# Hybrid decoder step on one core: the sample recurrence moved beside prompt attention, V pages moved to POOL's queue, matmul loops of sample attention reordered

## Chip, cores and metric

The kernel runs on 1 core of one Trainium2 chip, as one program. The metric is device time in microseconds, lower is better. The engines are named PE (TensorE, matmuls), DVE (VectorE), ACT (ScalarE), POOL (GpSimd) and SP (SyncE, which issues transfers).

## What is computed

One inference step of one decoder layer over 1024 prompt tokens (one sequence) and 8 sample sequences of 4 new tokens each, which attend to 1024 past keys held in a paged cache (8 pages of 128). All data is float32. The parts that matter here:

```python
proj = rmsnorm(x) @ w_in          # q, k, v for 4 heads, and the inputs of an RWKV group
# prompt: differential attention, causal, two softmaxes a head
wgt = p[:, :, 0] - lam * p[:, :, 1];  o = wgt @ v
# sample: the same over 1024 past keys out of cache pages plus 4 new ones
# RWKV-7 state, per sample sequence, 4 steps one after another:
sa = einsum('bhvk,bhk->bhv', s, -kk_t)
s  = s*w_t + sa[..., None]*(kk_t*a_t) + v_t[..., None]*k_t
y  = einsum('bhvk,bhk->bhv', s, r_t)
```

Outputs of both groups go through w_o, a gated convolutional FFN and a per-layer embedding (the "back half").

## The kernel before

The program is a row of blocks. In each block every engine has its own instruction stream, ordered by semaphores, and a barrier of all engines closes it (`kit.retire()`). The blocks around the change are, in order: the prompt's RWKV scan, `states.load` (the sample states' vectors and matrices into SBUF), `attend_prompt`, `attend_sample`, `states.unload` (the recurrence's results out) and `rwkv_finish`. The back half follows.

**The recurrence.** `SampleStates.recur` (L1637 records all of its instructions) advances all 64 states (8 sequences, 8 heads) on POOL: 4 steps of 19 `tensor_tensor` instructions on tiles up to 128x2048, each waiting on a semaphore for the one before. It reads and writes only the tiles `rs_*` in SBUF. `attend_sample` is handed it as `beside`, and POOL runs it there once it has filled the query tile.

**attend_prompt.** 4 heads of 8 units; a unit is a block of 128 queries against its causal keys, 128 to 1024 of them. Stages of a unit run with lags, written out by hand in `run_units`. PE: `score` (L532, L536) at lag 0, `turn` (transposes, L561) at lag 2, `values` (L572) at lag 3. DVE: `peak` (reduction of the scores in PSUM, L595, and the one-element scaling L598) for both softmaxes, then `weight` of the unit before: reciprocal (L604), L606, then the combination of the two softmaxes in two instructions, L610 (scaling, SBUF to SBUF) and L614 (multiply and add, two SBUF inputs), the second waiting for the first. In the last four units of a head DVE also makes one low part of the next head's q or k each (`low`, L585 and L588, two SBUF inputs); four such stand ahead of the first unit. ACT: exponentials (L657), copies out of PSUM, the high parts (`high`, L631). SP loads the next head's q and k (`ap_dup`) once the last unit of the head before has been evacuated and stored. POOL has nothing to do.

**attend_sample.** One round for each of 8 sequences, two buffers. PE's order is front(0), front(1), back(0), front(2), back(1), and so on. `front` multiplies the placed queries (`as_qb`, 32 columns a head: head h writes PSUM partitions 32h to 32h+31) with eight K pages (L803, two halves of 512 keys), the new keys (L806) and adds a mask (L808). DVE reduces the scores (L840), scales (L842), ACT takes the exponential (L890), DVE makes the combination weights (L845, L847, L852). `back` transposes (L777), DVE copies (L860, L861), and PE sums the values over 8 pages and the new ones (L791), again 32 PSUM partitions a head. In both loops the head is the inner index. DVE copies the round's queries (L837) as the first instruction of its front. SP issues the K pages (L724), ACT issues the V pages:

```python
act.wait_ge(S["summed"], i * 2 + b - 1)
pages(act, i * 2 + b, b, vp, a["v_pool"], v_in)     # 8 transfers of 256 KB, the page number read from the table
step(i * 2 + b, b, False)                           # the exponential
```

The line numbers of the profile are those of this file.

Of the kernel before, what the change touches and what calls it, by code (L numbers as in the profile page):

```python
# [13 lines left out]
ds = bass.ds  # L14

P = 128
# [430 lines left out]
def attend_prompt(kit, proj, oT, ident, identb, causal, neg_lam):  # L447
# [17 lines left out]
    head_out = [kit.sem(f"ap_head_out{b}") for b in range(2)]  # L465
    SCALE = DH ** -0.5
    with ExitStack() as ctx:
# [17 lines left out]
        early = lambda j, u, n: isinstance(j, int) and j * 2 * NQ + u < n  # L485

# [195 lines left out]
def attend_sample(kit, a, proj, oT, ident, identb, neg_lam_rows, beside):  # L682
# [14 lines left out]
    beside_done = kit.sem("as_beside_done")  # L697
    with ExitStack() as ctx:
# [47 lines left out]
        @block.gpsimd  # L746
        def _(pool):
            nc.gpsimd.memset(qd[:], 0.0).then_inc(S["q_zeroed"], 1)
            nc.gpsimd.memset(wT[:], 0.0).then_inc(S["w_zeroed"], 1)
            pool.wait_ge(S["small_in"], 16 * 5)  # L750
            pool.wait_ge(S["q_zeroed"], 1)
            pool.wait_ge(S["w_zeroed"], 1)
            for c in range(2):
                rows = slice(c * DH, (c + 1) * DH)
                for h in range(HEADS):
                    nc.gpsimd.tensor_copy(qd[rows, :, h, c * NT:(c + 1) * NT],
                                          qkv[rows, 0, h, :].rearrange("p (n t) -> p n t", t=NT))\
                        .then_inc(S["q_placed"], 1)
            pool.wait_ge(S["q_placed"], 2 * HEADS)

            beside(pool, beside_done)

        @block.tensor
        def _(pe):
# [6 lines left out]
            def back(n, b, turn, first):  # L771
# [13 lines left out]
                for j in range(PAGES + 1):  # L785
                    for h in range(HEADS):
                        if j < PAGES:
                            v, w = vp[:, b, j, h * P:(h + 1) * P], wT[:, b, j, h, :]
                        else:
                            v, w = vnew[:, h, :], wT[0:NS, b, j, h, :]  # L790
                        last = nc.tensor.matmul(pv[32 * h:32 * h + 32, 0:P], w, v, start=(j == 0), stop=(j == PAGES),  # L791
                                                skip_group_check=True)
                last.then_inc(S["summed"], 1)

            def front(n, b, turn, first):
# [4 lines left out]
                rows = lambda h: slice(32 * h, 32 * h + 32)  # L800
                for half in range(2):
                    for h in range(HEADS):
                        nc.tensor.matmul(sc[rows(h), half * 512:(half + 1) * 512], qb[:, b, h, :],  # L803
                                         kT[:, b, half * 4:half * 4 + 4, h, :], start=True, stop=True)
                for h in range(HEADS):
                    nc.tensor.matmul(sc[rows(h), 1024:W], qb[:, b, h, :], qkv[:, 1, h, :],  # L806
                                     start=True, stop=False, skip_group_check=True)
# [22 lines left out]
        def _(dve):  # L830
            dve.wait_ge(S["w_zeroed"], 1)
            dve.wait_ge(S["q_placed"], 2 * HEADS)
# [3 lines left out]
            def front(n, b, first):  # L836
                nc.vector.tensor_copy(qb[:, b], qd[:, ds(n, 1)].rearrange("p a h c -> p (a h) c"))\  # L837
                    .then_inc(S["q_picked"], 1)
# [46 lines left out]
        def _(act):  # L885
# [6 lines left out]
            act.wait_ge(S["table_in"], 16)  # L892
            pages(act, 0, 0, vp, a["v_pool"], v_in)
            pages(act, 1, 1, vp, a["v_pool"], v_in)
            step(0, 0, True)
            step(1, 1, True)
            with act.Fori(1, NB // 2) as i:
                for b in range(2):
                    act.wait_ge(S["summed"], i * 2 + b - 1)
                    pages(act, i * 2 + b, b, vp, a["v_pool"], v_in)  # L900
# [1652 lines left out]
def build(nc, a, o):  # L2553

    with ExitStack() as top:
# [79 lines left out]
        with ExitStack() as ctx:  # L2635
# [26 lines left out]
            attend_prompt(kit, proj, oT, ident[:], identb[:], causal[:], lam[:, 4:5])  # L2662
            kit.retire()
            attend_sample(kit, a, proj, oT, ident[:], identb[:], lam[:, 5:6], states.recur)
# [158 lines left out]
```

## Time and profile before

| | us |
|---|---|
| median of 3 runs | 2508.26 |
| lowest, highest | 2507.79, 2513.48 |
| the profiled execution: its time | 2507.79 |
| the profiled execution: its span, first to last instruction | 2506.1 |
| PE, DVE, ACT, POOL busy in the span | 2014.2, 1182.2, 833.4, 507.7 |
| PE's mean granted clock | 0.88 of full speed |

The profile is of one execution. Times in it are microseconds from the start of the span; a duration is an instruction's from its issue to its end, so that it includes what the instruction itself waits for inside its engine. A granted clock of 1.00 is 2.4 GHz, 0.50 is 1.2 GHz.

### The profile page before, as it was taken

Reading aid. Unit: us, or ns where it says so; the run is one execution under the profiler, and the core shown is the slowest. Engines: PE = TensorE matmul, PEld = TensorE weight load, DVE = VectorE, ACT = ScalarE, POOL = GpSimd, SP = SyncE. Lnnn points to the kernel's source line nnn. Section 1 sums busy time; section 2 is a strip of 40 time slices with the busy share of each in tenths; the row PEclk is TensorE's granted clock in tenths of the full one; section 3 lists DMA queues with packets and bytes.
Section 4 is the critical chain, followed back from the end, with each engine's and each line's share of the span. In section 5 each row is a group of like instructions: output and inputs, shape, how many; then the busy total and the mean of one; then the engine's idle time right before and its main releaser. Section 6 shows DMA issues by size and latency. Waiting matters only on the chain. (4 is left out here: it accounts for less than half of the span.)

```text
span 2506.1 us, 35811 instructions
## 1 busy us (share of the span) xinstructions
PE 2014.2 (80%) x13340; PEld 1911.7 (76%) x13340; DVE 1182.2 (47%) x1960; ACT 833.4 (33%) x1408; POOL 507.7 (20%) x606
## 2 busy tenths in 40 slices
PE   1999973449999993663563669899999998999997
PEld 1999972338989893553342569899999998999997
DVE  5001016646455523764331147665555566445475
ACT  3111114214333322552000146433333334434454
POOL 0000002443232120002994202211111110011022
PEclk9999995669999955886566589999999999999998
DMA  2222223010000005224762044211111113455433
GB/s 100 94 87 97 90 88 108 35 44 1 0 0 0 0 0 116 51 66 144 257 185 90 35 180 138 80 45 50 44 50 43 51 43 123 137 161 166 137 124 122
DMA packets 75720, 211.88 MB, mean 85 GB/s; under 512 B 11507, under 2 KB 17571, under 8 KB 75315
## 3 DMA queue, kind: packets, MB, share of 16 engines
q1 hardware_dynamic: 55986, 156.30, 20.1%
q0 software_dynamic: 8224, 31.81, 3.4%
q10 hardware_dynamic: 11392, 22.20, 2.8%
q8 instruction: 75, 1.23, 0.2%
q14 instruction: 43, 0.34, 0.0%
HBM read 179.04 MB, written 31.24 MB: 84 GB/s over the span
## 5 line engine op out<-in xcount | busy, mean ns | idle before, releaser
L1994 PE MATMUL bh_acc<-Mh,bh_wh 128*128 128x352 f32 x2016 | 658.9, 327 | 34.1 <-DVE bh_wl L2264 28.5
L1994 PE MATMUL bh_acc<-Ml,bh_wh 128*128 128x352 f32 x2016 | 651.9, 323 | 0.0
L1994 PE MATMUL bh_acc<-Mh,bh_wl 128*128 128x352 f32 x2016 | 651.8, 323 | 0.0
L1994 PEld LDWEIGHTS bh_acc<-Mh,bh_wh 128*128 128x128 f32 x2016 | 382.9, 190 | 36.8 <-DVE bh_wl L2264 29.8
L1994 PEld LDWEIGHTS bh_acc<-Ml,bh_wh 128*128 128x128 f32 x2016 | 383.6, 190 | 0.0
L1994 PEld LDWEIGHTS bh_acc<-Mh,bh_wl 128*128 128x128 f32 x2016 | 382.4, 190 | 0.0
L2264 DVE TENSOR_TENSOR bh_wl<-bh_raw,bh_wh 128x1024 fp32r<-128x1024 f32 x170 | 201.1, 1184 | 168.2 <-ACT bh_wh L2069 168.1
L403 PE MATMUL in_acc<-Hh,in_wh 128*128 128x352 f32 x624 | 202.2, 324 | 24.5 <-DVE in_wl L386 24.5
L2069 ACT ACTIVATE bh_wh<-bh_raw 128x1024 fp32r<-128x1024 f32 x170 | 174.0, 1024 | 119.4 <-PE bh_acc L1994 106.6
L403 PE MATMUL in_acc<-Hl,in_wh 128*128 128x352 f32 x624 | 200.7, 322 | 0.0
L403 PE MATMUL in_acc<-Hh,in_wl 128*128 128x352 f32 x624 | 200.5, 321 | 0.0
L2304 DVE TENSOR_TENSOR cv_u<-bh_acc,ffn_r 128x352 f32<-128x352 f32 x132 | 67.8, 513 | 191.9 <-PE bh_acc L1994 189.9
L386 DVE TENSOR_TENSOR in_wl<-in_raw,in_wh 128x1024 fp32r<-128x1024 f32 x26 | 31.8, 1225 | 251.1 <-ACT in_wh L374 251.1
L403 PEld LDWEIGHTS in_acc<-Hh,in_wh 128*128 128x128 f32 x624 | 117.6, 188 | 24.6 <-DVE in_wl L386 24.6
L532 PE MATMUL ap_sc<-ap_kh,ap_qs 128*128 128x512 f32 (+3 forms) x96 | 46.0, 480 | 91.9 <-DVE ap_kl L588 47.6
L403 PEld LDWEIGHTS in_acc<-Hl,in_wh 128*128 128x128 f32 x624 | 117.8, 189 | 0.0
L403 PEld LDWEIGHTS in_acc<-Hh,in_wl 128*128 128x128 f32 x624 | 117.5, 188 | 0.0
L288 ACT ACTIVATE in_out<-in_acc 128x1056 f32<-128x1056 f32 x26 | 27.4, 1053 | 250.9 <-PE in_acc L403 250.9
L2113 ACT ACTIVATE cv_v<-cv_u,par 128x352 f32<-128x352 f32 (+1 forms) x66 | 45.3, 686 | 175.5 <-DVE cv_u L2304 76.9
L532 PEld LDWEIGHTS ap_sc<-ap_kh,ap_qs 128*128 128x128 f32 x96 | 23.4, 243 | 98.2 <-issue 48.3
L2113 ACT ACTIVATE cv_g<-cv_u,par 128x352 f32<-128x352 f32 (+1 forms) x66 | 45.3, 686 | 119.7 <-DVE cv_u L2304 73.7
L1304 PE MATMUL rt_q<-rt_wz,rt_ubd 128*128 128x128 f32 (+1 forms) x640 | 81.5, 280 | 4.1 <-DVE rt_ubd L1373 3.4
(327 smaller groups left out, 3450.3 us busy)
## 6 DMA issues: line engine op xcount, KB each, us to landing
bh_raw<-dram_w_down SPq DMA_DIRECT2D x48, 512.0 KB, 3.6
bh_raw<-dram_w_up SPq DMA_DIRECT2D x44, 512.0 KB, 3.6
as_vp<-dram_v_pool ACTq DMA_DIRECT2D x64, 256.0 KB, 3.2
as_kT<-dram_k_pool SPq DMA_DIRECT2D x64, 256.0 KB, 3.6
dram_projT<-in_out POOLq DMA_DIRECT2D x26, 528.0 KB, 3.0
in_raw<-dram_w_in SPq DMA_DIRECT2D x26, 512.0 KB, 3.6
bh_raw<-dram_w_o SPq DMA_DIRECT2D x24, 512.0 KB, 3.7
bh_raw<-dram_w_gate SPq DMA_DIRECT2D x24, 512.0 KB, 3.7
```

Source lines behind the costliest of these rows:

```text
L288: self.nc.scalar.activation(self.out[:, b], self.acc[:, b, :, 0:self.parts[0][1]], ACT.Copy).then_inc(self.drained, 1)
L386: nc.vector.tensor_tensor(wl[:, buf], raw[:, buf], wh[:, buf].bitcast(F32), ALU.subtract).then_inc(residued, 1)
L403: last = nc.tensor.matmul(acc[:, b, n, 0:size], w[:, buf, k, :], x[:, u * kt + k, at:at + size], start=(u == 0 and k == 0 and q == 0), sto ...
L532: last = nc.tensor.matmul(sc[:, c, at:at + n], qs[:, hb, c, i * P:(i + 1) * P], k[:, hb, c, at:at + n], start=(k is kh), stop=(k is kl and ...
L1304: last = mm(q0[b][:, p, 0:w], ubd[:, b, p, :], side(src[:, b, p])[:, 0:w], start=True, stop=True)
L1994: ins = mm(out, w(k), x, start=first and k == 0 and q == 0, stop=last and k == len(xs) - 1 and q == 2)
L2069: nc.scalar.activation(whs[b][:, 0:n], raws[b][:, 0:n], ACT.Copy).then_inc(rounded, 1)
L2113: nc.scalar.activation(conv_of(m, t), u[m % 2][:, cols(t)], ACT.Identity, bias=tap("cb", m), scale=tap("cw0", m)).then_inc(tap0, 1)
L2264: nc.vector.tensor_tensor(wls[b][:, 0:n], raws[b][:, 0:n], whs[b][:, 0:n].bitcast(F32), ALU.subtract).then_inc(residued, 1)
L2304: ins = nc.vector.tensor_tensor(z[:, 2 + at:2 + at + w], src[:, 0:w], R1[:, at:at + w], ALU.mult)
```

## The change

`attend_prompt` is handed the recurrence and gets a POOL stream that runs it; `attend_sample` no longer has it. In `attend_sample` POOL now copies each round's queries (`pick`) and issues the V pages, in the place of DVE's copy and ACT's issues. In `front` and in the value sum of `back` the head becomes the outer index, so that all instructions of one head follow one another.

```diff
--- before.py
+++ after.py
@@ -444,7 +444,7 @@
         step(HEADS // 2, u)
 
 
-def attend_prompt(kit, proj, oT, ident, identb, causal, neg_lam):
+def attend_prompt(kit, proj, oT, ident, identb, causal, neg_lam, beside):
 
 
 
@@ -463,6 +463,7 @@
              "w_first", "weighted", "turned", "kept", "summed", "evacuated", "high", "low")
     S = {n: kit.sem("ap_" + n) for n in names}
     head_out = [kit.sem(f"ap_head_out{b}") for b in range(2)]
+    beside_done = kit.sem("ap_beside_done")
     SCALE = DH ** -0.5
     with ExitStack() as ctx:
         dup = kit.sb(ctx, "ap_dup", [P, 2, 2, SEQ])
@@ -483,6 +484,10 @@
         unit = lambda j, u: j * (2 * NQ) + u
         head_of = lambda j, u: j * 2 + u // NQ
         early = lambda j, u, n: isinstance(j, int) and j * 2 * NQ + u < n
+
+        @block.gpsimd
+        def _(pool):
+            beside(pool, beside_done)
 
         @block.sync
         def _(sp):
@@ -679,7 +684,7 @@
             run_units(act, ((keep_v, 0), (exponential, 0), (keep, 2), (leave, 3), (split, 0)))
 
 
-def attend_sample(kit, a, proj, oT, ident, identb, neg_lam_rows, beside):
+def attend_sample(kit, a, proj, oT, ident, identb, neg_lam_rows):
 
 
 
@@ -694,7 +699,6 @@
     S = {n: kit.sem("as_" + n) for n in names}
     k_in = [kit.sem(f"as_k_in{b}") for b in range(2)]
     v_in = [kit.sem(f"as_v_in{b}") for b in range(2)]
-    beside_done = kit.sem("as_beside_done")
     with ExitStack() as ctx:
         table = kit.sb(ctx, "as_table", [1, NB * PAGES], I32)
         qkv = kit.sb(ctx, "as_qkv", [P, 3, HEADS, NS])
@@ -758,7 +762,21 @@
                         .then_inc(S["q_placed"], 1)
             pool.wait_ge(S["q_placed"], 2 * HEADS)
 
-            beside(pool, beside_done)
+            def pick(n, b, first):
+                if not first:
+                    pool.wait_ge(S["scored"], n - 1)
+                nc.gpsimd.tensor_copy(qb[:, b], qd[:, ds(n, 1)].rearrange("p a h c -> p (a h) c"))\
+                    .then_inc(S["q_picked"], 1)
+            pick(0, 0, True)
+            pick(1, 1, True)
+            pool.wait_ge(S["table_in"], 16)
+            pages(pool, 0, 0, vp, a["v_pool"], v_in)
+            pages(pool, 1, 1, vp, a["v_pool"], v_in)
+            with pool.Fori(1, NB // 2) as i:
+                for b in range(2):
+                    pick(i * 2 + b, b, False)
+                    pool.wait_ge(S["summed"], i * 2 + b - 1)
+                    pages(pool, i * 2 + b, b, vp, a["v_pool"], v_in)
 
         @block.tensor
         def _(pe):
@@ -782,14 +800,13 @@
                 pe.wait_ge(S["kept"], n + 1)
                 if not first:
                     pe.wait_ge(S["evacuated"], n)
-                for j in range(PAGES + 1):
-                    for h in range(HEADS):
+                for h in range(HEADS):
+                    for j in range(PAGES + 1):
                         if j < PAGES:
                             v, w = vp[:, b, j, h * P:(h + 1) * P], wT[:, b, j, h, :]
                         else:
                             v, w = vnew[:, h, :], wT[0:NS, b, j, h, :]
-                        last = nc.tensor.matmul(pv[32 * h:32 * h + 32, 0:P], w, v, start=(j == 0), stop=(j == PAGES),
-                                                skip_group_check=True)
+                        last = nc.tensor.matmul(pv[32 * h:32 * h + 32, 0:P], w, v, start=(j == 0), stop=(j == PAGES))
                 last.then_inc(S["summed"], 1)
 
             def front(n, b, turn, first):
@@ -797,14 +814,13 @@
                 pe.wait_ge(S["q_picked"], n + 1)
                 if not (isinstance(n, int) and n == 0):
                     pe.wait_ge(S["exped"], n)
-                rows = lambda h: slice(32 * h, 32 * h + 32)
-                for half in range(2):
-                    for h in range(HEADS):
-                        nc.tensor.matmul(sc[rows(h), half * 512:(half + 1) * 512], qb[:, b, h, :],
-                                         kT[:, b, half * 4:half * 4 + 4, h, :], start=True, stop=True)
                 for h in range(HEADS):
-                    nc.tensor.matmul(sc[rows(h), 1024:W], qb[:, b, h, :], qkv[:, 1, h, :],
-                                     start=True, stop=False, skip_group_check=True)
+                    rows = slice(32 * h, 32 * h + 32)
+                    for half in range(2):
+                        last = nc.tensor.matmul(sc[rows, half * 512:(half + 1) * 512], qb[:, b, h, :],
+                                                kT[:, b, half * 4:half * 4 + 4, h, :], start=True, stop=True)
+                    last = nc.tensor.matmul(sc[rows, 1024:W], qb[:, b, h, :], qkv[:, 1, h, :],
+                                            start=True, stop=False, skip_group_check=True)
                 nc.tensor.matmul(sc[:, 1024:W], identb, mask[:, ds(n * NS, NS)], start=False, stop=True,
                                  skip_group_check=True).then_inc(S["scored"], 1)
 
@@ -829,13 +845,10 @@
         @block.vector
         def _(dve):
             dve.wait_ge(S["w_zeroed"], 1)
-            dve.wait_ge(S["q_placed"], 2 * HEADS)
             dve.wait_ge(S["v_turned"], 1)
             nc.vector.tensor_copy(vnew[:].rearrange("p h c -> p (h c)"), vps[0:NS, :]).then_inc(S["v_kept"], 1)
 
             def front(n, b, first):
-                nc.vector.tensor_copy(qb[:, b], qd[:, ds(n, 1)].rearrange("p a h c -> p (a h) c"))\
-                    .then_inc(S["q_picked"], 1)
                 dve.wait_ge(S["scored"], n + 1)
                 nc.vector.tensor_reduce(small[:, b, 0:1], sc[:, 0:W], AX, ALU.max).then_inc(S["peaked"], 1)
                 dve.wait_ge(S["peaked"], n + 1)
@@ -889,15 +902,10 @@
                     act.wait_ge(S["turned"], n - 1)
                 nc.scalar.activation(pexp[:, b, :], sc[:, 0:W], ACT.Exp, bias=small[:, b, 1:2], scale=SCALE,
                                      accum_out=small[:, b, 2:3]).then_inc(S["exped"], 1)
-            act.wait_ge(S["table_in"], 16)
-            pages(act, 0, 0, vp, a["v_pool"], v_in)
-            pages(act, 1, 1, vp, a["v_pool"], v_in)
             step(0, 0, True)
             step(1, 1, True)
             with act.Fori(1, NB // 2) as i:
                 for b in range(2):
-                    act.wait_ge(S["summed"], i * 2 + b - 1)
-                    pages(act, i * 2 + b, b, vp, a["v_pool"], v_in)
                     step(i * 2 + b, b, False)
 
 NPAIR = 4
@@ -2659,9 +2667,9 @@
                 rwkv_scan(kit, NR, BK, ELC, Y, o["wkv_prompt"])
             states = SampleStates(kit, ctx)
             states.load(kit, a["wkv"], o["sd"])
-            attend_prompt(kit, proj, oT, ident[:], identb[:], causal[:], lam[:, 4:5])
+            attend_prompt(kit, proj, oT, ident[:], identb[:], causal[:], lam[:, 4:5], states.recur)
             kit.retire()
-            attend_sample(kit, a, proj, oT, ident[:], identb[:], lam[:, 5:6], states.recur)
+            attend_sample(kit, a, proj, oT, ident[:], identb[:], lam[:, 5:6])
             states.unload(kit, o, ident[:], Y)
             kit.retire()
             rwkv_finish(kit, a, spill, epsc[:, 1:2], param, Y, ident[:], blockcol[:])
```

## Rows read from the trace of the kernel before

**Rows 1.** The page's part 4: the chain that ended last, by line.
```profile
PE bh_acc L1994 35%; DVE bh_wl L2264 1%; DVE ffn_g L2272 1%; DVE mixed L2286 1%; DVE Ml L2348 1%; PE bh_wide L1972 0%; DVE Ml L2359 0%; ACT bh_wh L2069 0%; PE bh_tot L1959 0%; DVE mixed L2364 0%; ACT ffn_g L2079 0%; DVE Ml L2354 0%; DVE ffn_g L2469 0%; DVE cv_u L2304 0%; DVE Ml L2291 0%
```

**Rows 2.** Stages: stretch, length, busy of each engine (instructions), clock, DMA share, GB/s.
```profile
961.70:1170.00 208.30, 121.15 (x720) 102.41 (x720) 128.20 (x276) 100.52 (x217) 0.00 (x0) 0.77 0.31 74
...
1188.30:1319.80 131.50, 83.33 (x920) 56.54 (x920) 48.75 (x70) 9.85 (x16) 126.95 (x59) 0.61 0.68 217
```

**Rows 3.** Timelines of POOL and SP, sample attention: start, duration, instruction.
```profile
1176.58 4.49 POOL L1637 TENSOR_TENSOR rs_tmp<-rs_st,rs_vec 128x2048 f32<-128x2048 f32 x1
...
1321.60 0.39 SPq L743 DMA_DIRECT2D dram_oT<-as_out  x1
...
1343.64 0.24 POOL L1637 TENSOR_TENSOR rs_y<-rs_tmp 128x32 f32<-128x32 f32 x1
```

**Rows 4.** Groups on POOL, 1170 to 1345: count, busy, mean ns, idle before.
```profile
L1637 POOL TENSOR_TENSOR rs_tmp<-rs_tmp 128x1024 f32<-128x1024 f32 (+4 forms) x40 | 40.5, 1011 | 3.1
L1637 POOL TENSOR_TENSOR rs_tmp<-rs_st,rs_vec 128x2048 f32<-128x2048 f32 x8 | 36.1, 4511 | 0.6
```

**Rows 5.** Timelines of POOL and DVE in the preparation stage, 522 to 530.
```profile
522.57 2.86 POOL L1142 TENSOR_TENSOR BK<-rp_ta,rp_te 128x1024 f32<-128x1024 f32 x1 [9.85 <-DVE rp_ta L1116]
525.33 3.42 POOL L1144 TENSOR_TENSOR BK<-Km,rp_te 128x1024 f32<-128x1024 f32 x1
...
523.21 3.34 DVE L1120 TENSOR_TENSOR rp_tq<-rp_tq,Km 128x1056 f32<-128x1056 f32 x1
526.48 3.36 DVE L1122 SCALAR_TENSOR_TENSOR NR<-rp_tk,rp_te 128x1024 f32<-128x1024 f32 x1
```

**Rows 6.** Timeline of DVE in a sample round, the recurrence running on POOL.
```profile
1192.26 1.26 DVE L840 TENSOR_REDUCE as_small<-as_sc 128x1 f32<-128x1056 f32 x1 [11.11 <-PE as_sc L808]
1193.55 0.15 DVE L842 TENSOR_SCALAR as_small<-as_small 128x1 f32<-128x1 f32 x1
...
1195.45 4.24 DVE L852 TENSOR_SCALAR as_combs<-as_comb,as_small 128x16 f32<-128x16 f32 x1
```

**Rows 7.** Prompt attention, DVE by line: count, ns min/median/max, first and last start.
```profile
L595 DVE TENSOR_REDUCE ap_small<-ap_sc x64: 280/754/1221, 981.1 to 1153.2; 128x1 f32<-128x128 f32 x8, 128x1 f32<-128x256 f32 x8, 128x1 f32<-128x384 f32 x8, 128x1 f32<-128x512 f32 x8
...
L585 DVE TENSOR_TENSOR ap_qs<-ap_dup,ap_qs x10: 1219/1222/1224, 975.3 to 1145.1; 64x1024 fp32r<-64x1024 f32 x10
...
L610 DVE TENSOR_SCALAR ap_wgt<-ap_pexp,ap_small x32: 276/512/746, 984.6 to 1158.1; 128x128 f32<-128x128 f32 x4, 128x256 f32<-128x256 f32 x4, 128x384 f32<-128x384 f32 x4, 128x512 f32<-128x512 f32 x4
...
L614 DVE SCALAR_TENSOR_TENSOR ap_wgt<-ap_pexp,ap_small,ap_wgt x32: 350/818/1285, 985.0 to 1159.0; 128x128 f32<-128x128 f32 x4, 128x256 f32<-128x256 f32 x4, 128x384 f32<-128x384 f32 x4, 128x512 f32<-128x512 f32 x4
```

**Rows 8.** Waits, 961 to 1170: waiter <- awaited: us, times, longest.
```profile
DVE ap_qs L585 <- ACT ap_qs L631: 37.8, 4, 15.2
DVE ap_small L595 <- PE ap_sc L536: 26.2, 23, 3.5
```

**Rows 9.** Timeline of sample rounds, all engines, 1188 to 1262.
```profile
1188.33 3.64 PE L803 MATMUL as_sc<-as_kT,as_qb 128*32 128x512 f32 x16 [12.18 <-DMA as_kT<-dram_k_pool]
...
1230.75 8.53 ACTq L724 DMA_DIRECT2D as_vp<-dram_v_pool  x8
...
1237.14 0.21 PE L808 MATMUL as_sc<-as_mask,identb 128*128 128x32 bf16 x1
...
1241.94 3.64 PE L791 MATMUL as_pv<-as_vp,as_wT 128*32 128x128 f32 x64 [2.51 <-issue]
...
1261.80 0.15 PEld L791 LDWEIGHTS as_pv<-as_vnew,as_wT 32*32 32x32 f32 x8 [0.20 <-issue]
```

**Rows 10.** Timeline, prompt's end; stages at L1572's transposes (PE, PEld, clock, DMA).
```profile
1162.52 3.51 PE L572 MATMUL ap_pv<-ap_wT,ap_vt 128*128 128x128 f32 x30
...
536.00:538.00 2.00, 2.00 (x13) 1.45 (x11) 0.56 0.00 0
538.00:540.00 2.00, 1.12 (x11) 0.75 (x8) 1.00 0.00 0
```

**Rows 11.** POOL's transfers of the first projection: count, ns min/median/max, first and last start.
```profile
L293 POOL DMA_DIRECT2D dram_projT<-in_out x26: 532/532/706, 74.8 to 361.3; - x26
```

## The prediction, made before the changed kernel was run

> **What bounds the kernel now.** I read the page first. The chain that ended last runs through TensorE in the back half (L1994, 35% of the span) [rows 1], behind the attention stages. These end in barriers of all engines and nothing of the back half starts before, so what they gain or lose moves the end one for one. The table of stages then gives the two blocks concerned: prompt attention, where POOL is idle, and the sample rounds, eight in 131.5 us or 16.4 us each, where POOL works 127 us and TensorE's mean clock is 0.61 [rows 2]. POOL's timeline shows why: its recurrence runs from 1176.58 to 1343.88 us, while the sample attention's last store is issued at 1321.60 and is done by about 1324 [rows 3]. So some 20 us of the block are a tail in which only POOL works. The recurrence is 76 instructions, 161 us busy and 167.3 us of wall [rows 3, 4].
>
> **Part one, the recurrence moves under prompt attention.** In the sample block it hid beneath 131 us of attention and cost the tail; that tail goes: -20.2 us (1344.3 less 1324.1). In its new place it needs 167 us inside a block of 208 us, so by length it fits. The price is what it does to VectorE. The timelines of the preparation stage show VectorE and POOL taking turns: a POOL product from 522.57 to 525.43, a VectorE product issued at 523.21 that ends at 526.55 (3.34 us; a product of about this width, L585 in [rows 7], takes 1.22), the next POOL product then to 528.75, the next VectorE one to 529.84 [rows 5]. An instruction of one engine waits for the whole instruction of the other, and the one already waiting goes first. Which VectorE instructions wait: in the sample block the one-element scaling L842 takes 0.15 us beside POOL, but the 16-column scaling L852 takes 4.24 us, and the reduction out of PSUM, L840, keeps its 1.26 us [rows 6]. In prompt attention that means three kinds [rows 7]: L610 (SBUF to SBUF, same form as L852), L614 (two SBUF inputs, as in [rows 5]), and the splits L585 and L588 (two SBUF inputs). There are 32, 32 and 20 of them, four of the splits ahead of the first unit and four in each head.
>
> Price of one wait. A VectorE instruction that arrives at a random moment waits half the length of the POOL instruction in progress, weighted by length: 20 of 4.5 us, 8 of 3.62 and 40 that halve from 2.3 to 0.3 us [rows 4] give 1.7 us. One right behind another waits a full POOL instruction: 161.6/76 = 2.1 us by plain mean, 2.8 when weighted by the long one in front of it; I take 2.5. So a unit (one block of 128 queries) pays 1.7 + 2.5 = 4.2 us, and one with a split 2.5 more. How many units? POOL starts with the block at 961.7; the first split comes at 975.3 and the first reduction at 981.1, from where a unit takes 5.5 us of before ((1153.2 - 981.1)/31) [rows 7]. Each VectorE instruction of these kinds holds POOL up by its own length, about 35 us in all, so the recurrence lasts 167 + 35 = 202 us. Of these 19 pass ahead of the units, and the four opening splits add 1.7 + 3 x 2.5 = 9.2. The other 174 us hold 17 units of 10.1 us: 5.5 + 4.2 + half a split (1.25), less 0.85 absorbed, below. Gross: 9.2 + 17 x 4.2 + 8 x 2.5 = 101 us. VectorE paces the big units, but has slack: it waits 26.2 us in 23 pieces for scores, and (37.8 - 15.2)/3 = 7.5 us in each later head for ScalarE's split [rows 8]. I count 10 us of the first and 5 of the second as absorbed; not all of it, as the split waits for a load that SyncE issues only when the head before has left, and so comes later as well. Net +86 us. Bounds: only one wait a unit and nothing behind it, 17 x 1.7 + 9 less 15, +23; every one of the 46 waits at 2.8, less 15, +114. The new block lasts about 294 us, longer than the recurrence, so nothing waits for the recurrence at its end. The wait on POOL's own semaphore delays only POOL.
>
> **Part two, head outermost in the two matmul loops.** Each of the four heads writes its own 32 PSUM partitions. In the order of before, four heads follow one another: 16 instructions of 1.06 us finish in 3.64 us, so four ran at once; for the values 64 in 3.64 us [rows 9]. The new order issues one head's instructions behind each other on the same 32 columns. The 16 stand in four sets of four, (3.64 - 0.2 of tail)/4 = 0.86 us each at clock 0.50; one alone streams as long as its set, so 16 take 13.7 us at 0.50 and 6.84 at 1.00. With new keys and mask a front is 7.5 us at full clock. Values: full-width 128-column matmuls in a row took 3.51/30 = 0.117 us each near full clock [rows 10], so 72 take 8.4; the switch between 128-row and 32-row operands shows 0.20 us [rows 9] and now happens some six times more: 9.6 us. Between the end of a round's scores (its front) and its values lie reduction, exponential, scaling and the copy, 1237.35 to 1241.94 less 0.4 us of waiting: 4.2 us [rows 9], with the transposes inside it. They must follow in this order on TensorE, so a round is 7.5 + 4.2 + 9.6 = 21.3 us. The clock can fall in the 4.2 us; I add 0.7: 22 us. Is full clock granted for matmuls on 32 columns? A run of 24 such transposes had 0.56, then 1.00 [rows 10], so yes. Eight rounds and 2 us of warming up: 178 us against 131.5, +47. Bounds: 18.6 a round, +17; 25 a round, +69.
>
> The Trainium skill (TensorEngine Tiling (Array Packing), Key Properties) has it that changing the tiling mode drains TensorE. The trace agrees as far as the 0.20 us shows.
>
> **Part three, V pages on POOL's queue, query copy on POOL.** ScalarE no longer spends 8.5 us a round issuing eight pages ahead of its exponential [rows 9], and the query copy leaves VectorE. Both were in the old round; the new round of 22 us has no term for them, as TensorE sets it. POOL's new queue in order: copy for n, wait for the values of n-2, eight pages for n, copy for n+1. A POOL transfer takes 0.53 us to issue [rows 11]; with the register load some 1 us, so 8 to 10 us for eight. Scores n+1 need the copy one round after that wait ended: hidden while a page costs under 2.6 us. The pages have about 34 us to land. The first K pages lose V's competition and come about 2 us sooner: -2. Without that cover, each us beyond 2.6 costs 8 a round.
>
> **Sum.** +86 + 47 - 20 - 2 = +111 us. The profiled execution took 2507.79 us (the median of the three is 2508.26, so the same within 0.5): 2619 us.
>
> **Rivals.**
> (a) Moved recurrence nearly free: L614 gets in right behind L610, as the copy behind L852 may have done, and slack swallows the rest. [rows 5] speak against it. +23 in place of +86: 2556 us, down to 2540 with short rounds.
> (b) TensorE is kept at 0.50 in the sample rounds. For it: the mean of 0.61 there with TensorE busy 63% of the time. Against: [rows 10]. A round is 14.4 + 4.2 + 18.9 = 37.5 us, +169 in place of +47: 2741 us.
> (c) The order is neutral: TensorE still overlaps four heads, a front stays 3.7 and the values 4.1 us, and a round, freed of the page issues, is 12 us: -35 in place of +47. With the stalls as forecast 86 - 35 - 22 = +29, 2537 us. This one mechanism can end on the other side: from stalls below 57 us, inside part one's bounds, the kernel is faster, at 23 us by 34: 2474 us. For it: nothing in the rows runs two such instructions of one head apart. Against: the four instructions of each head fill the whole 3.64 us, with no room left on the same columns [rows 9].
> (d) Weight loads no longer hide. In a row on the same 32 columns each load (0.10 to 0.18 us) would lie open: 72 + 24 of them at 0.1, +9.6 a round, +77: 2696 us. Of the 24 transposes of [rows 10], 13 started in 2 us at clock 0.56, or 0.154 each with their loads, which speaks against it. The Trainium skill (TensorE: Matmul & The Clock Gate, Part 3: Packing small matmuls — row/col tiling) says that a load overlaps running matmuls only where the row group differs, and here it is the same.
>
> **Numbers.** Forecast 0.66, (a) 0.10, (b) 0.07, (c) 0.10 (0.03 of it on the faster side), (d) 0.04, other 0.03. The forecast's own range, parts at moderate bounds: 2580 to 2665. To leave out no more than 2 in 10 it reaches down to (c) and (a), 2536, and up to 2680. A change within 0.3% (7.5 us) is about what measurement cannot tell from none; only sums that cancel by luck land there. Slower 0.95, same 0.02, faster 0.03.
>
> **What would show it.** Prompt block about 294 us with POOL busy some 200, L610 and L614 at means of 2 us and more against 0.5 and 0.8, L595 unchanged; POOL silent after it but for copies and pages. Sample rounds of 22 us, TensorE busy over 85% at clock near 0.9, the scores' 16 instructions taking 7 us or more; no tail. If the reductions grew too, or L614 stayed at 0.8, part one is wrong; if 16 scores still take 3.6 us, part two; if scores wait for the copy of queries, part three.

## The result, and the profile after

| | before | changed |
|---|---|---|
| median, us | 2509.27 | 2587.45 |
| lowest to highest, us | 2507.79 to 2513.48 | 2583.82 to 2591.53 |
| span of the profiled execution, us | 2506.1 | 2590.6 |

Each median is over four runs. The ratio is 1.0309, with a 95% interval from 1.0289 to 1.033: the change costs 78 us. The forecast was 2619 us, 111 us more than before. Its direction holds, and so does the mechanism of the larger term; both large terms were too big, the second because one step of it failed.

The stages come first. The first stretch is prompt attention, the second the sample rounds, the third what follows them until the states are stored. The columns are those of [rows 2], which this answers.

```profile
core 0: us, PE busy (x) PEld busy (x) DVE busy (x) ACT busy (x) POOL busy (x), PEclk, DMA share, GB/s
965.60:1247.10 281.50, 137.27 (x720) 114.47 (x720) 220.10 (x276) 101.09 (x217) 181.44 (x76) 0.69 0.23 55
1264.10:1425.60 161.50, 141.56 (x920) 93.75 (x920) 20.42 (x63) 9.86 (x16) 31.32 (x61) 0.87 0.58 186
1425.60:1429.70 4.10, 1.09 (x8) 0.86 (x8) 0.58 (x2) 0.00 (x0) 0.00 (x0) 0.90 0.10 16
```

Prompt attention takes 281.5 us against 208.3, +73. The sample rounds take 161.5 against 131.5, +30. The stretch in which only POOL worked is gone: between the last value and the next stage's transposes lie 13.1 us where 33.7 lay, -20.6. The first scores start 1.3 us sooner after the first read of the page table. That sums to +81.3 us, and the two spans differ by 84.5; the changed execution had also reached prompt attention 3.9 us later (965.6 against 961.7), in stages that the change does not touch. Such offsets come and go from run to run (958.8 to 968.6 us in the kernels below), so below I compare the lengths of blocks, not moments.

Next the groups of VectorE over the prompt block, as in [rows 7] (L600, L590, L593, L615 and L619 are L595, L585, L588, L610 and L614 of before):

```profile
L619 DVE SCALAR_TENSOR_TENSOR ap_wgt<-ap_pexp,ap_small,ap_wgt 128x128 f32<-128x128 f32 (+7 forms) x32 | 61.0, 1905 | 3.7 <-DVE ap_wgt L615 0.5
...
L600 DVE TENSOR_REDUCE ap_small<-ap_sc 128x1 f32<-128x128 f32 (+7 forms) x64 | 48.1, 752 | 17.3 <-PE ap_sc L541 16.6
L615 DVE TENSOR_SCALAR ap_wgt<-ap_pexp,ap_small 128x128 f32<-128x128 f32 (+7 forms) x32 | 46.0, 1439 | 0.0
L593 DVE TENSOR_TENSOR ap_kl<-ap_dup,ap_kh 128x1024 fp32r<-128x1024 f32 x10 | 29.7, 2973 | 0.0
L590 DVE TENSOR_TENSOR ap_qs<-ap_dup,ap_qs 64x1024 fp32r<-64x1024 f32 x10 | 22.5, 2260 | 31.0 <-ACT ap_qs L636 30.8
```

The reduction out of PSUM still takes 0.75 us. The four groups that read and write SBUF grow from 66.8 us in all to 159.2. The timeline shows one such meeting, the same pattern as [rows 5]:

```profile
1000.52 4.52 POOL L1645 TENSOR_TENSOR rs_tmp<-rs_st,rs_vec 128x2048 f32<-128x2048 f32 x1
1000.55 4.58 DVE L615 TENSOR_SCALAR ap_wgt<-ap_pexp,ap_small 128x128 f32<-128x128 f32 x1
1005.12 5.42 POOL L1645 TENSOR_TENSOR rs_tmp<-rs_tmp 128x1024 f32<-128x1024 f32 x5
1005.25 2.34 DVE L619 SCALAR_TENSOR_TENSOR ap_wgt<-ap_pexp,ap_small,ap_wgt 128x128 f32<-128x128 f32 x1
...
1009.14 0.58 DVE L615 TENSOR_SCALAR ap_wgt<-ap_pexp,ap_small 128x256 f32<-128x256 f32 x1
...
1009.84 0.55 DVE L619 SCALAR_TENSOR_TENSOR ap_wgt<-ap_pexp,ap_small,ap_wgt 128x256 f32<-128x256 f32 x1
```

A 128-column scaling whose own form took 0.28 us before lasts 4.58, to the end of the POOL instruction that began 0.03 us ahead of it; the addition behind it then waits out the first of the next POOL row. The pair of the next unit, twice as wide, meets the short additions at the end of that row and takes 0.58 and 0.55 us.

### The profile page after: what moved, and what is told of

It reads as the page before. It is cut to its first block and busy times, and to the rows that moved or that the text cites. A ratio compares the mean times of both kernels' runs of the same rounds, so it can differ in the third digit from the quotient of the medians.

```text
span 2590.6 us, 35820 instructions
## 1 busy us (share of the span) xinstructions
PE 2092.7 (81%) x13340; PEld 1962.7 (76%) x13340; DVE 1241.9 (48%) x1952; ACT 833.8 (32%) x1407; POOL 564.4 (22%) x679
## 3 DMA queue, kind: packets, MB, share of 16 engines
q8 instruction: 75, 1.23, 0.2%
## 5 line engine op out<-in xcount | busy, mean ns | idle before, releaser
L2077 ACT ACTIVATE bh_wh<-bh_raw 128x1024 fp32r<-128x1024 f32 x170 | 174.0, 1024 | 119.7 <-PE bh_acc L2002 106.6
L293 POOL DMA_DIRECT2D dram_projT<-in_out x26 | 14.0, 540 | 347.4 <-ACT in_out L288 347.4
L662 ACT ACTIVATE ap_pexp<-ap_sc,ap_small 128x128 f32<-128x128 f32 (+7 forms) x64 | 47.3, 740 | 118.2 <-DVE ap_small L603 117.7
```

The costliest lines, as they stand in the source:

```text
L662: nc.scalar.activation(pexp[:, b, c, 0:keys], sc[:, c, 0:keys], ACT.Exp, bias=small[:, b, 2 + c:3 + c], scale=SCALE, accum_out=small[:, b, ...
L2077: nc.scalar.activation(whs[b][:, 0:n], raws[b][:, 0:n], ACT.Copy).then_inc(rounded, 1)
```

## Why 73 and not 86: the stall, counted

The same two lines, split at the moment at which the recurrence ends (columns: stretch, its length, VectorE's busy time in that line with the count, and the clock and DMA shares). L615 first:

```profile
997.00:1152.90 155.90, 38.49 (x18) 0.66 0.16 37
1152.90:1247.10 94.20, 7.55 (x14) 0.80 0.29 73
```

and L619:

```profile
997.00:1152.90 155.90, 48.71 (x18) 0.66 0.16 37
1152.90:1247.10 94.20, 12.25 (x14) 0.80 0.29 73
```

Eighteen units ran beside the recurrence (17 forecast), each of 155.9/18 = 8.7 us (10.1 forecast). The pair cost (38.49 + 48.71)/18 = 4.8 us a unit there and (7.55 + 12.25)/14 = 1.4 after it. Against the 1.33 us of before that is +3.5 a unit, where the forecast had 4.2. The same 18 units of before had 8.82 us in L610 and 13.93 in L614, so the scaling waited (38.49 - 8.82)/18 = 1.65 us each, where the forecast had 1.7, and the addition (48.71 - 13.93)/18 = 1.9, where it had 2.5: the second wait is the one that was too big. The row of five POOL additions above is the likely reason: they are short, and VectorE gets in between them with little delay. How many of the 18 additions fell on such a row was not counted. The first four splits cost 11.6 us (9.2 forecast) and the eight later ones beside the recurrence 16.2 (20 forecast). VectorE's busy time grew by 220.1 - 128.2 = 91.9 us (101 forecast). The waits say what of that was absorbed; [rows 8] had 26.2 and 37.8:

```profile
DVE ap_qs L590 <- ACT ap_qs L636: 30.8, 3, 16.4
DVE ap_small L600 <- PE ap_sc L541: 16.6, 16, 3.4
```

9.6 us came out of the waits for scores and 7.0 out of those for ScalarE's split, against 10 and 5 forecast. 91.9 less 16.6 is 75, and the block grew by 73.

## A sample round after

One round of the changed kernel, TensorE and POOL, with one row of weight loads (PEld; other rows left out):

```profile
1376.42 1.94 PE L820 MATMUL as_sc<-as_kT,as_qb 128*32 128x512 f32 x6
...
1378.16 0.23 PE L822 MATMUL as_sc<-as_qkv,as_qb 128*32 128x32 f32 x2
...
1379.02 0.54 POOL L728 DMA_DIRECT2D as_vp<-dram_v_pool  x1 [0.69 <-issue]
1379.05 0.22 PE L822 MATMUL as_sc<-as_qkv,as_qb 128*32 128x32 f32 x2
...
1380.98 0.19 PE L824 MATMUL as_sc<-as_mask,identb 128*128 x1
...
1385.16 3.24 PE L809 MATMUL as_pv<-as_vp,as_wT 128*32 128x128 f32 x16 [2.04 <-issue]
...
1386.99 0.30 POOL L768 COPY as_qb<-as_qd 128x128 f32 x1
1388.33 0.40 PE L809 MATMUL as_pv<-as_vnew,as_wT 32*32 32x128 f32 x2
1388.66 1.67 PEld L809 LDWEIGHTS as_pv<-as_vp,as_wT 128*32 128x32 f32 x16 [0.20 <-issue]
1388.66 1.93 PE L809 MATMUL as_pv<-as_vp,as_wT 128*32 128x128 f32 x16
...
1395.25 1.93 PE L820 MATMUL as_sc<-as_kT,as_qb 128*32 128x512 f32 x6
```

Scores with mask take from 1376.42 to 1381.0, 4.6 us (7.5 forecast). The gap to the values, 1381.0 to 1385.16, is 4.2 us (4.2 forecast), and the values take 10.1 (9.6 forecast, and 0.7 for the clock). This round is 18.8 us from scores to scores and the one before it 20.2; the five from 1298.27 to 1395.25 take 19.4 each, with the values at 10.2 to 11.7. Eight of 19.4 are 155 of the 161.5 us. The start is slower than that: the first two scores take 6.8 and 7.3 us, mostly at the low clock, and the second wait 5.85 us for K pages, some 10 us in all. A V page costs POOL 0.54 us of issue and 0.69 of register load, 1.23 in all, and the copy for the next scores is done at 1387.29, eight microseconds before they start: the transfers and the copy are hidden, as forecast.

## The experiments

Two blocks are given for each kernel, both read from its timeline: the prompt block, from the first load of a head to SyncE's first read of the page table, and the sample block, from there to the transposes of `rs_yt`. Before, they are 211.2 and 180.6 us; changed, 284.4 and 188.7. Times are medians; ratios are to the kernel before. The blocks are those of one execution, so that a price read from them can differ by some us from that of the medians.

| kernel | us | ratio, interval | prompt block | sample block |
|---|---|---|---|---|
| recurrence moved, nothing else | 2553.62 | 1.018, 1.0159 to 1.0201 | 285.1 | 149.5 |
| loop orders turned, nothing else | 2549.41 | 1.0173, 1.0154 to 1.0193 | 208.6 | 219.4 |
| changed, old loop orders | 2523.19 | 1.0069, 1.005 to 1.0087 | 285.4 | 119.6 |
| changed, old order for values only | 2543.38 | 1.0144, 1.0119 to 1.017 | 283.8 | 142.4 |
| changed, V pages on ScalarE | 2605.89 | 1.0401, 1.0376 to 1.0426 | 282.9 | 204.5 |
| changed, POOL in quarters | 2539.94 | 1.0142, 1.0118 to 1.0166 | 238.6 | 186.4 |
| quarters and old orders | 2479.13 | 0.9891, 0.9872 to 0.9909 | 238.6 | 121.6 |
| the same, halves | 2504.73 | 0.9979, 0.9967 to 0.9992 | 263.2 | 121.4 |
| the same, all at 512 or less | 2478.40 | 0.9884, 0.9857 to 0.9912 | 239.4 | 121.9 |
| the same, all at 256 or less | 2485.15 | 0.9907, 0.9882 to 0.9933 | 246.0 | 121.9 |
| quarters, old orders, scaling on ScalarE | 2489.51 | 0.9936, 0.9917 to 0.9955 | 249.5 | 119.5 |

**The recurrence alone.** The kernel before, with this part of the change:

```diff
-            attend_prompt(kit, proj, oT, ident[:], identb[:], causal[:], lam[:, 4:5])
+            attend_prompt(kit, proj, oT, ident[:], identb[:], causal[:], lam[:, 4:5], states.recur)
...
-            attend_sample(kit, a, proj, oT, ident[:], identb[:], lam[:, 5:6], states.recur)
+            attend_sample(kit, a, proj, oT, ident[:], identb[:], lam[:, 5:6])
```

> The kernel before with the recurrence alone moved beside prompt attention; loop orders, V pages on ScalarE and the query copy on VectorE stay as before. My account (whole-instruction waits between VectorE and POOL, measured at +73 us in the changed kernel's prompt block): prompt block about 281 us against 208; no tail (-20); and the sample rounds get shorter, since the query copy (3.44 us ahead of the scores) and the 16-column scaling no longer wait for POOL: 16.4 us goes to about 14, -17 to -20 for eight. Total near 2509 + 73 - 20 - 18 = 2544 us. Rival one (the rounds of before were bound by the pages or by TensorE, not by VectorE's waits): rounds stay at 16.4, 2562 us. Rival two (the prompt block grew in the changed kernel for another reason than POOL's work): prompt block 208, under 2490 us.

The prompt block grew by 73.9 us, as in the changed kernel: nothing but the recurrence is needed for it. The sample block shrank by 31 us, the tail and 10.5 more; I had expected 18 more. The copy of the queries and the 16-column scaling no longer wait for POOL (means 0.22 and 0.23 us), but ScalarE's page issues now come up as the next limit, as the wait ahead of six of the eight exponentials is put down to issue:

```profile
ACT as_pexp L891 <- issue: 87.0, 6, 14.7
```

**The loop orders alone.** The kernel before, with head outermost in both loops.

```diff
-                for j in range(PAGES + 1):
-                    for h in range(HEADS):
+                for h in range(HEADS):
+                    for j in range(PAGES + 1):
```

(and the same in the scores)

> The kernel before with nothing but the two loop orders turned (head outermost); recurrence, pages and query copy stay. My account after seeing the changed kernel (values at 10 us in place of 4, scores about 1 us longer because full clock makes up for the lost overlap, plus the waits of VectorE that before had and the changed kernel had not): rounds of 23 to 24 us, the rounds outlast the recurrence, block end about 37 us later: 2546 us. Rival: TensorE's order costs nothing and the 20.2 us rounds of the changed kernel come from POOL's queue of pages and copies: rounds near 16.4, 2509 us.

+42.5 us against 37 expected, with 38.8 of it in the sample block. POOL's queue of pages is not in this kernel, so the order makes the long rounds by itself.

**The changed kernel with the old orders.** The reverse of that edit.

> The changed kernel with the two loop orders of before (head innermost); recurrence beside prompt attention, pages and query copy on POOL. If the turned order is what makes rounds of 20.2 us, a round is now 4 (scores) + 4.5 (reduction to copy) + 4 (values) = 12.5 us, or what the transfers allow: 4.2 MB a round at the 393 GB/s seen for a moment is 10.7 us, at the 340 seen in the old block 12.3. Eight rounds 98 to 104 us against 161.5: 2587 - 60 = 2527 us, slower than before by 18. Rival: POOL's queue of pages sets the round, then rounds stay near 20 and the time near 2587. Against the run with the recurrence alone moved this shows what ScalarE's page issues cost: about 2 us a round, 16 us.

2523.19 us: the turned order costs 64 us in the changed kernel (69 between the two sample blocks). One round, TensorE and the end of POOL's pages before it:

```profile
1303.05 0.54 POOL L728 DMA_DIRECT2D as_vp<-dram_v_pool  x1 [0.68 <-issue]
...
1303.62 0.29 POOL L768 COPY as_qb<-as_qd 128x128 f32 x1
...
1303.97 1.92 PE L821 MATMUL as_sc<-as_kT,as_qb 128*32 128x512 f32 x16 [0.40 <-POOL as_qb L768]
1305.71 0.24 PE L824 MATMUL as_sc<-as_qkv,as_qb 128*32 128x32 f32 x8
...
1310.08 3.32 PE L809 MATMUL as_pv<-as_vp,as_wT 128*32 128x128 f32 x64 [2.05 <-issue]
1313.33 0.42 PE L809 MATMUL as_pv<-as_vnew,as_wT 32*32 32x128 f32 x8
```

These scores are what the rows of before lacked, the four heads interleaved at full clock: with new keys and mask 1.9 us against 4.6 with the head outermost. The values take 3.7 us, though most of them fall at the low clock, as this row of their stretch shows (the clock is the third number from the end):

```profile
1311.00:1312.00 1.00, 1.00 (x25) 1.00 (x21) 0.00 (x0) 0.00 (x0) 0.54 (x1) 0.50 1.04 410
```

With the head outermost they take 8.8 at full clock (four times the 2.2 us between 1388.66 and 1390.86 above), so at one clock the two orders lie further apart than 3.7 and 8.8. The weight loads of the scores show the sets of four, 0.43 us apart once running; at the low clock of [rows 9] they were 0.86 apart:

```profile
1304.43 0.13 PEld L821 LDWEIGHTS as_sc<-as_kT,as_qb 128*32 128x32 f32 x4 [0.30 <-issue]
1304.86 0.13 PEld L821 LDWEIGHTS as_sc<-as_kT,as_qb 128*32 128x32 f32 x4 [0.30 <-issue]
```

So the forecast's reading of four at once was right. What the turned order does in its place is seen by asking how many score instructions are under way at single moments; the number behind the x is their count, away from the handovers, where the tails of finished ones are counted too. The changed kernel:

```profile
1376.60:1376.62 0.02, 0.02 (x1) 1.00 0.00 0
...
1377.60:1377.62 0.02, 0.02 (x2) 1.00 0.00 0
...
1379.30:1379.32 0.02, 0.02 (x2) 1.00 0.50 205
```

and the one with the old orders, in the first set of four:

```profile
1304.15:1304.17 0.02, 0.02 (x4) 1.00 1.08 410
```

One, then two at a time. A head still takes 1.73 us (its new keys start at 1378.16, the head having begun at 1376.42), but the next head's new keys follow at 1379.05, 0.89 us later and not 1.73: each head starts when the one before is half done. The forecast had them strictly one behind another. For the values that is what happens: heads start at 1388.66 and 1390.86, each when the one before is done. Why the scores overlap by half and the values not at all, no run here shows.

The first scores of this kernel's eight rounds start at 1259.7 and the last score instruction at 1336.3, 10.9 us a round. The whole stretch, and one of its later rounds:

```profile
1259.70:1340.00 80.30, 56.43 (x758) 40.10 (x758) 19.17 (x56) 9.85 (x16) 28.91 (x57) 0.77 0.95 352
...
1304.00:1314.45 10.45, 7.71 (x116) 5.91 (x116) 2.58 (x8) 1.23 (x2) 4.59 (x9) 0.84 1.04 410
```

The 16 DMA engines are busy 95% of the time. TensorE waits 20.2 us for K pages, all of it ahead of the first scores (12.5) and the second (7.8). From 1294.0 on four rounds take 9.9 to 10.5 us, and the last four scores wait 0.4 to 0.7 us for POOL's copy of the queries. The two rows of POOL above show why: the copy stands behind eight page issues of 1.23 us each, which with it fill 10.1 us. So POOL's queue and the transfers are both full in these rounds, and TensorE's own work (2.1, 4.2 and 3.7) is hardly shorter; no run here tells which of the first two is the limit.

**Which of the two loops.** The changed kernel, with the values' loop of before:

```diff
-                for h in range(HEADS):
-                    for j in range(PAGES + 1):
+                for j in range(PAGES + 1):
+                    for h in range(HEADS):
```

> The changed kernel with only the scores' loop turned (head outermost), the values' loop as before. The two turned loops together cost 64 us over the old-order kernel (2587 against 2523). The changed kernel's timeline has scores of 4.6 us a round at full clock against 3.9 at the low one, and values of 10.3 against 4. By that the values carry some 50 us and the scores 14 or less: near 2537 us. If the clock stays at half speed once the values are short, the scores take 7 us, 3 more a round: 2550. Rival, the working in my prediction: scores 7.5 us a round against 3.7, +30 us, 2553, whatever the clock.

The scores' order costs 20 us (2543.38 against 2523.19) and the values' order on top of it 44. A front of this kernel:

```profile
1324.20 2.70 PE L821 MATMUL as_sc<-as_kT,as_qb 128*32 128x512 f32 x6
...
1327.62 1.05 PE L821 MATMUL as_sc<-as_kT,as_qb 128*32 128x512 f32 x4
...
1329.52 0.19 PE L825 MATMUL as_sc<-as_mask,identb 128*128 x1
```

It takes 5.5 us: the first six instructions are slower than the 1.94 us they had in the changed kernel, the later sets of four are at full speed. I had given the scores' order 14 us over the old one at full clock and 27 at the low one; 20 is between, and the clock is low for about the first third of these scores.

**V pages back on ScalarE.** The changed kernel with `pages(act, ...)` ahead of the exponential.

> The changed kernel with the V pages back on ScalarE's queue (ahead of its exponential), all else as changed. My prediction gave the move no term of its own in the new round, which would make this 2587 us again. Against that stands the order of the new round: ScalarE may issue pages only when a round's values are done, takes 8.5 us for eight, and its exponential would be due 4.6 (scores) + 1.5 (reduction) = 6.1 us after that moment; so 2.4 us a round would show, 17 to 20 in all: 2605 us.

```profile
1333.78 8.20 ACTq L728 DMA_DIRECT2D as_vp<-dram_v_pool  x8
1342.15 1.14 ACT L898 ACTIVATE as_pexp<-as_sc,as_small 128x1056 f32<-128x1056 f32 x1 [21.90 <-issue]
```

+18 us: the exponential starts 0.17 us after the last page is issued. The move to POOL is thus worth 18 us in the changed kernel, and with the copy 30 in the old order (2553.62 against 2523.19).

**Is it the whole instruction that VectorE waits for?** Changed kernel, the same arithmetic in shorter POOL instructions:

```diff
-                self.nc.gpsimd.tensor_tensor(out, x, y, op).then_inc(done, 1)
-                count += 1
+                wide = len(out.shape) == 3 and out.shape[2] == 64
+                for v in ((slice(0, 8), slice(8, 16), slice(16, 24), slice(24, 32)) if wide else (slice(0, 32),)):
+                    self.nc.gpsimd.tensor_tensor(out[:, v], x[:, v], y[:, v], op).then_inc(done, 1)
+                    count += 1
                 pool.wait_ge(done, count)
```

> The changed kernel with each 2048-element instruction of the recurrence issued as four of 512 elements; the arithmetic is the same. If a VectorE instruction waits for the whole POOL instruction in progress, the mean wait of a random arrival falls from 1.7 to about 0.65 us and that right behind another from 2.5 to about 1.1, so the prompt block grows by about 42 us in place of 73: about 2556 us, with means of L615 and L619 nearer 1.0 and 1.4 us than 1.4 and 1.9. Rival: the two engines share a port by bandwidth, so that only POOL's busy time counts: the split changes nothing or adds its own overhead, 2587 to 2595 us.

The first four pieces in the timeline, and the two groups of VectorE:

```profile
960.49 4.92 POOL L1647 TENSOR_TENSOR rs_tmp<-rs_st,rs_vec 128x512 f32<-128x512 f32 x4 [19.39 <-POOLq L1593]
```

```profile
L619 DVE SCALAR_TENSOR_TENSOR ap_wgt<-ap_pexp,ap_small,ap_wgt 128x128 f32<-128x128 f32 (+7 forms) x32 | 46.5, 1454 | 3.7 <-DVE ap_wgt L615 0.5
...
L615 DVE TENSOR_SCALAR ap_wgt<-ap_pexp,ap_small 128x128 f32<-128x128 f32 (+7 forms) x32 | 35.3, 1103 | 0.0
```

The block's growth falls from 73 to 27 us, and the kernel gains 47 with no work removed; POOL even works longer (4.92 us for four pieces, 4.49 for the whole). Sharing by bandwidth is ruled out. The gain is larger than the 31 us expected.

**Both repairs, and the size of a piece.** Four kernels on the old orders.

> The changed kernel with both repairs: the loop orders of before, and the recurrence's 2048-element instructions in four pieces. If the two prices are independent, as stages divided by barriers should be, they add: the prompt block +27 us over before (as with the quarters alone), the sample block 61 us shorter than before (as with the old order alone), so 2507 + 27 - 61 = 2473 us, faster than before by some 1.3%. Rival: the clock or the transfers react to the two together; then the sum fails and the time lies near 2500.

> The kernel with both repairs, but the recurrence's 2048-element instructions in two pieces of 1024 in place of four of 512. The prompt block cost 73 us more than before with whole instructions and 27 with quarters. If a VectorE instruction waits for the POOL instruction in progress, halves lie between, near +45: 2479 + 18 = 2497 us. Rival: only the longest instructions hurt (those that outlast what VectorE had in hand), then halves already give most of it, 2480 us.

> The kernel with both repairs, and the first addition of each reduction tree (1024 elements, 2.3 us, eight of them) in two pieces as well, so that no POOL instruction is over 512 elements. Same rule: eight waits of up to 2.3 us become waits of 1.2, some 4 us less in the prompt block: 2475 us, about the same as with quarters alone.

> The kernel with both repairs and every POOL instruction of the recurrence at 256 elements or fewer. The waits of VectorE shorten again (pieces of 0.6 us), by some 10 us if nothing else changed. But a piece costs about 0.11 us of its own (four quarters took 4.92 us against 4.49 for the whole), and some 160 more pieces add 18 us to a recurrence that already took 214 us of wall in a block of 239: 232 us and more, about as long as the block would be. So the recurrence itself becomes the end of the block: no gain, 2475 to 2485 us. Rival: the waits go on shrinking with the pieces and the recurrence still ends in time, 2468 us.

The prices add: 27 in one block, 59 off the other, and 2479.13 us is 1.1% under the kernel before. With the piece at 2048, 1024 and 512 elements the prompt block grows by 74, 52 and 27 us. Halves gained less than I had put on them (+45 expected). Splitting the 1024-element additions too changes nothing that can be told. At 256 elements VectorE is freer still (L619 at 1.06 us), but the block is longer, because its end is now POOL's:

```profile
1196.21 5.91 POOL L1650 TENSOR_TENSOR rs_tmp<-rs_tmp 128x256 f32<-128x256 f32 x9
1202.20 0.24 POOL L1650 TENSOR_TENSOR rs_y<-rs_tmp 128x32 f32<-128x32 f32 x1
1203.51 0.26 SPq L733 DMA_DIRECT2D as_table<-dram_table  x1
```

The recurrence takes 242 us and the next stage starts 1.1 us after it.

**The scaling on ScalarE.** On top of both repairs:

```diff
-                nc.vector.tensor_scalar(wgt[:, b, 0:keys], pexp[:, b, 0, 0:keys], small[:, b, 6:7], None,
-                                        ALU.mult).then_inc(S["w_first"], 1)
...
+                nc.scalar.activation(wgt[:, b, 0:keys], pexp[:, b, 0, 0:keys], ACT.Copy,
+                                     scale=small[:, b, 6:7]).then_inc(S["w_first"], 1)
```

> The kernel with both repairs, and in prompt attention the first scaling (L615, 1.1 us beside the split recurrence, 35 us in all) on ScalarE in place of VectorE. VectorE then has one exposed instruction a unit in place of two: 10 to 15 us less, near 2462 us. Rival: VectorE had slack and the hand-over to ScalarE and back (exponential, reciprocal, scaling, addition in a row) lengthens each unit by what it saves: no change against the kernel with both repairs, or some us more.

The rival won: 10 us slower than without it, all in the prompt block. VectorE's addition (L615 here) now stands still for ScalarE in each of the 32 units, longer in all than the 35 us that left it:

```profile
DVE ap_wgt L615 <- ACT ap_wgt L667: 73.9, 32, 10.2
```

## Why the prediction was right, and where it missed

- **Part one, +86, measured +73.** The mechanism is shown by two runs: the recurrence alone brings the whole +74, and shorter POOL instructions take most of it back. The mis-sized terms are the wait of a unit (4.2 forecast, 3.5 measured, nearly all of it in the addition's 2.5 that measured 1.9) and the length of the recurrence (202 us forecast, 187 measured: POOL was held up by 20 us, not 35). I gave the addition behind a scaling a full POOL instruction of 2.5 us each time; behind the tail of a reduction tree it pays much less, as the 0.55 us above shows for one. The Trainium skill (SBUF — State Buffer, Who interferes with whom) says of a VectorE instruction in a mode of two ports, beside one of GpSimd, that whichever issues first keeps the shared ports for its whole length; the 4.58 us beside 4.52 and the run in quarters agree.
- **The tail, -20.2, measured -20.6.** The first K pages, -2, measured -1.3.
- **Part two, +47, measured +30.** The term that missed is the front, 7.5 us forecast and 4.6 measured, 23 us over eight rounds. The time of one instruction (0.86 us at the low clock, 0.43 at the full one) and the four-fold overlap of before were read rightly; the step that failed is "the new order issues one head's instructions behind each other", taken to mean that heads do not overlap at all. In the scores they overlap by half, two instructions at a time; in the values the step holds. The values (9.6 and 0.7 forecast, 10.1 measured, 10.2 to 11.7 in the other rounds with scores behind them) and the gap (4.2, 4.2) were right. The start cost some 10 us, not 2; by that and by the slightly longer values 7 of the 23 came back, which is luck.
- **Part three, 0, measured hidden.** A page costs 1.23 us against the bound of 2.6. With rounds of 10 us, as in the old order, it no longer is quite: the scores wait 0.4 to 0.7 us for the copy behind the pages. The run with the pages back on ScalarE shows that this part saves 18 us within the new round; the forecast counted that saving by leaving the page issues out of its round of 22 us.
- **The rivals.** (a) A nearly free recurrence: refuted, 73 against 23 us. (b) The clock at 0.50: refuted, 0.87 granted. (c) A neutral order: refuted, 64 us; but its claim about the old round was good, 12 us forecast and 10.9 measured, so the sample block had much to gain without the turned loops. (d) Open weight loads: refuted. The 16 value instructions of a head on the same rows and columns take 1.93 us, 0.12 each, as in [rows 10], and their 16 loads, of 1.67 us, lie inside that time; the rule that (d) names from the Trainium skill is not borne out here.
- The sum: 111 forecast against 84.5 in the profiled execution. 13 of the difference are part one, 17 part two, and 3.9 of offset ahead of both blocks, which no step foresaw, go the other way.

## What to carry to other kernels

Before moving POOL work beside VectorE, multiply the number of VectorE instructions that read and write SBUF by the length of the POOL instructions they will meet, and cut these as short as the length of the block allows: here the move cost the prompt block 73 us with whole instructions and 27 with quarters. Independent matmuls on different column groups belong next to each other in program order; grouping them by head cost 64 us. A change of several parts should be timed by part: this one held a saving of 30 us (pages and copy on POOL) under two costs, and the kernel without the turned loops and with short POOL instructions is 1.1% faster than before. Most of that is not the recurrence's: its move takes 31 us off the sample block (with the recurrence alone moved) and costs 27 in the prompt block even in quarters. The two parts are tied, as POOL is free for the pages only once the recurrence has left; a kernel that leaves the recurrence where it was and moves only pages and copy was not run.

## What the runs showed of the hardware that was not expected

- With four matmuls in a row on one group of 32 columns and the next four on another, TensorE ran two at a time: a new head every 0.89 us, though each took 1.73. Interleaved one by one, four ran at a time. The whole of the scores took 4.6 against 1.9 us, both at full clock. In the values, with 18 in a row on each group, no two heads overlapped: 8.8 us at full clock, against 3.7 interleaved, most of that at the low clock.
- The 4.2 MB of a round came in 10.45 us, at 410 GB/s, with pages issued from SyncE and from POOL at once.
- The price of a POOL piece is small: 0.11 us for each of four, 5.48 us for the eight of a 2048-element product against 4.49 whole (in the kernel with pieces of 256).
